# Expert input and output rows stored side by side: one 8 KB gather a choice in place of two of 4 KB, with the expert arithmetic in batches of two rows

### What does this kernel compute?

```python
def one(xb):                                                  # 128 tokens
    q = (xb @ wq).reshape(PEER_BLOCK, PEER_HEADS, 2, PEER_HALF)
    s = jnp.einsum('thpd,hpnd->thpn', q, keys).astype(jnp.float32)
    s_top, i_top = lax.top_k(s, PEER_TOPK)
    cand = s_top[:, :, 0, :, None] + s_top[:, :, 1, None, :]
    cand_idx = i_top[:, :, 0, :, None] * PEER_N_KEYS + i_top[:, :, 1, None, :]
    best, pos = lax.top_k(cand.reshape(PEER_BLOCK, PEER_HEADS, PEER_TOPK * PEER_TOPK), PEER_TOPK)
    idx = jnp.take_along_axis(cand_idx.reshape(...), pos, axis=-1)
    g = jax.nn.softmax(best, axis=-1)
    ue = jnp.take(u_tab, idx, axis=0)
    ve = jnp.take(v_tab, idx, axis=0)
    act = jax.nn.gelu(jnp.einsum('td,thkd->thk', xb, ue).astype(jnp.float32), approximate=False)
    return jnp.einsum('thk,thkd->td', (g * act).astype(ve.dtype), ve)
```

### What does the change do?

The host lays the rows of the two tables side by side, so that one expert is one row of 8 KB, and one gather brings both. There are eight slots of 8 KB a partition in the same memory as the sixteen of 4 KB before. A slot is free when the matmuls on its output row are done. Dots, gelu, weights, diagonals and sums of a unit go in eight batches of two rows; the weights of a batch are made after the dots of the batch behind it. The choice of experts is cut in two: the first part (`choose_lists`) stands in the middle of a unit, the second (`choose_best`) at its end. Parts of the norm at the stage's end move into the last two units, and the loads and stores there wait for other counts.

```diff
-        U_SLOTS = V_SLOTS = DIAGS = 8
-        u_row, v_row = ([room[:].rearrange("p k n -> p (k n)")[:, s * D:(s + 1) * D] for room in rooms for s in range(4)] for rooms in (ring, early))
+        SLOTS = DIAGS = 8
+        BATCH = 2
+        BATCHES = TOPK // BATCH
+        pair_row = [room[:].rearrange("p k n -> p (k n)")[:, s * 2 * D:(s + 1) * 2 * D] for room in (*ring, *early) for s in range(2)]
+        u_row, v_row = [r[:, 0:D] for r in pair_row], [r[:, D:2 * D] for r in pair_row]
...
-                sp.wait_ge(u_used, TOPK * units - U_SLOTS // 2)
+                for b in range(3):
+                    sp.wait_ge(x_done, b + 1)
+                    sp.dma_start(x_to(b), x_tok[:, b, :]).then_inc(stored, 16)
+                sp.wait_ge(v_used, TOPK * units - SLOTS + 2)
                 sp.dma_start(ring[0][:], w_next).then_inc(stored, 16)
-                sp.wait_ge(u_used, TOPK * units)
+                sp.wait_ge(v_used, TOPK * units - SLOTS + 4)
                 for cond in range(2):
                     for j in range(2):
                         sp.dma_start(vec[:, cond, j, :], mod_row(T, l + 1, cond, j)).then_inc(vec_in, 16)
-                for b in range(NB):
+                for b in range(3, NB):
                     sp.wait_ge(x_done, b + 1)
                     sp.dma_start(x_to(b), x_tok[:, b, :]).then_inc(stored, 16)
...
-                def gather(rows, arrived, table, n, s):
-                    slot = s % len(rows)
-                    nc.gpsimd.indirect_dma_start(rows[slot], None, table, bass.IndirectOffsetOnAxis(
-                        ap=index[n % 4][:, s:s + 1], axis=0)).then_inc(arrived[slot], 16)
-
-                for n in range(units + 1):
-                    if n < units:
-                        pool.wait_ge(routed, n + 1)
-                    for s in range(0, TOPK, 2):
-                        if n < units:
-                            if TOPK * n + s >= U_SLOTS:
-                                pool.wait_ge(u_used, TOPK * n + s + 2 - U_SLOTS)
-                            pool.sem_inc(going, 1)
-                            for j in (s, s + 1):
-                                gather(u_row, u_in, T["peer_u"], n, j)
-                        if n:
-                            if TOPK * (n - 1) + s >= V_SLOTS:
-                                pool.wait_ge(v_used, TOPK * (n - 1) + s + 2 - V_SLOTS)
-                            pool.sem_inc(going, 1)
-                            for j in (s, s + 1):
-                                gather(v_row, v_in, T["peer_v"], n - 1, j)
+                def gather(n, s):
+                    slot = s % SLOTS
+                    nc.gpsimd.indirect_dma_start(pair_row[slot], None, T["peer_uv"], bass.IndirectOffsetOnAxis(
+                        ap=index[n % 4][:, s:s + 1], axis=0)).then_inc(uv_in[slot], 16)
+
+                for n in range(units):
+                    pool.wait_ge(routed, n + 1)
+                    for s in range(0, TOPK, BATCH):
+                        if TOPK * n + s >= SLOTS:
+                            pool.wait_ge(v_used, TOPK * n + s + BATCH - SLOTS)
+                        pool.sem_inc(going, 1)
+                        for j in range(s, s + BATCH):
+                            gather(n, j)
...
-                def choose(n):
+                def choose_lists(n):
...
+                    assert step.n == LISTS_STEPS, step.n
+
+                def choose_best(n):
+
+                    step = Steps(dve, dve_steps, n * CHOICE_STEPS + LISTS_STEPS)
                     dve.sem_inc(picking, 1)
...
+                def choose(n):
+                    choose_lists(n)
+                    choose_best(n)
...
-                def normalised(b):
-                    x, h, cond = x_tok[:, b, :], h_new[:, b, :], b // (NB - 1)
+                def normal_rows(b):
+                    x = x_tok[:, b, :]
+                    if b == 0:
+                        dve.wait_ge(gb_in, 32)
                     tail(V.scalar_tensor_tensor(x, x, mv[:, b, 0:1], gb[:, 0, :], ALU.subtract, ALU.mult))
                     V.scalar_tensor_tensor(x, x, root[:, b:b + 1], gb[:, 1, :], ALU.mult, ALU.add).then_inc(x_done, 1)
+
+                def modulated(b):
+                    x, h, cond = x_tok[:, b, :], h_new[:, b, :], b // (NB - 1)
                     dve.wait_ge(x_done, b + 1)
                     tail(V.tensor_tensor(h, x, vec[:, cond, 1, :], ALU.mult))
                     V.tensor_tensor(h, h, vec[:, cond, 0, :], ALU.add).then_inc(h_done, 1)
...
+                def dots(n, j):
+                    for s in range(BATCH * j, BATCH * (j + 1)):
+                        row = u_row[s % SLOTS]
+                        dve.wait_ge(uv_in[s % SLOTS], (l * units + n) * 32 + 16 * (s // SLOTS + 1))
+                        V.tensor_tensor_reduce(out=row, in0=row, in1=ps_h[:], scale=1.0, scalar=0.0, op0=ALU.mult,
+                                               op1=ALU.add, accum_out=dot[n % 2][:, s:s + 1]).then_inc(u_used, 1)
+
+                def weigh(n, j):
+                    at = slice(BATCH * j, BATCH * (j + 1))
+                    dve.wait_ge(gelu_done, BATCHES * n + j + 1)
+                    if j == 0:
+                        V.reciprocal(total[n % 2][:], total[n % 2][:]).then_inc(recip_done, 1)
+                        dve.wait_ge(recip_done, 2 * n + 1)
+                        V.tensor_scalar(soft[n % 2][:], soft[n % 2][:], total[n % 2][:, 0:1], None, ALU.mult).then_inc(recip_done, 1)
+                        dve.wait_ge(recip_done, 2 * n + 2)
+                    V.tensor_tensor(wgt[n % 2][:, at], act_v[n % 2][:, at], soft[n % 2][:, at], ALU.mult).then_inc(w_ready, 1)
+
+                def between(n, j):
+
+                    if n == units - 2:
+                        if j in (2, 4, 6):
+                            again(j // 2 - 1)
+                        if j == 2:
+                            residual(0)
+                        if j == 4:
+                            gather_sum(n - 1)
+                            residual(1)
+                        if j == 6:
+                            residual(2)
+                    elif n == units - 1:
+                        if j == 1:
+                            inverse(0, 0, 3)
+                        if j in (1, 2, 3):
+                            normal_rows(j - 1)
+                        if j == 4:
+                            gather_sum(n - 1)
+                            again(3)
+                        if j == 5:
+                            residual(3)
+                        if j == 6:
+                            again(4)
+                    else:
+                        if j == 3 and n:
+                            gather_sum(n - 1)
+                        if j == 4:
+                            choose_lists(n + 2)
+
                 for n in range(units):
                     h, b = where(n)
                     dve.wait_ge(rows_ready, n + 1)
-                    for s in range(TOPK):
-                        row = u_row[s % U_SLOTS]
-                        dve.wait_ge(u_in[s % U_SLOTS], (l * units + n) * 32 + 16 * (s // U_SLOTS + 1))
-                        V.tensor_tensor_reduce(out=row, in0=row, in1=ps_h[:], scale=1.0, scalar=0.0, op0=ALU.mult,
-                                               op1=ALU.add, accum_out=dot[n % 2][:, s:s + 1]).then_inc(u_used, 1)
-                    dve.wait_ge(gelu_done, n + 1)
-                    V.reciprocal(total[n % 2][:], total[n % 2][:]).then_inc(recip_done, 1)
-                    dve.wait_ge(recip_done, n + 1)
-                    V.scalar_tensor_tensor(wgt[n % 2][:], act_v[n % 2][:], total[n % 2][:], soft[n % 2][:], ALU.mult, ALU.mult).then_inc(w_ready, 1)
-                    if n == 0:
-                        head_low_of(4)
-                        low(1)
+                    for j in range(BATCHES):
+                        dots(n, j)
+                        if n == 0 and j == 1:
+                            head_low_of(4)
+                        if n == 0 and j == 5:
+                            low(1)
+                        if j:
+                            weigh(n, j - 1)
+                            between(n, j)
+                    weigh(n, BATCHES - 1)
                     if n + 2 < units:
-                        choose(n + 2)
-                    if n:
-                        gather_sum(n - 1)
-                    if n == units - 2:
-                        for c in range(3):
-                            again(c)
-                            residual(c)
-                    if n == units - 1:
-                        again(3)
-                        residual(3)
+                        choose_best(n + 2)
                     if b == NB - 1 and h + 2 < PH:
                         low(h + 2)
-                again(NB - 1)
-                dve.wait_ge(u_used, TOPK * units)
+                gather_sum(units - 1)
+                residual(4)
                 dve.wait_ge(vec_in, 64)
```

(85 more changed lines are left out.)

### Where does the old version spend its time?

How to read it: one execution, slowest core, us unless ns; L and a number is a source line. 1 busy time by engine, 2 the same in 40 slices (tenths; PEclk the granted TensorE clock), 3 DMA queues, 4 the chain that set the end, 5 groups by cost and what they waited for, 6 DMA issues and landing times. The chain is left out here.

```text
span 7250.4 us, 96397 instructions
## 1 busy us (share of the span) xinstructions
PE 5815.7 (80%) x37272; PEld 4093.9 (56%) x37272; DVE 4029.4 (56%) x8192; ACT 1884.7 (26%) x3577; POOL 2795.0 (39%) x2937
## 2 busy tenths in 40 slices
PE   7888999796677777777688899987867777777775
PEld 7778998594333333333277799976833333333332
DVE  3664322657666666665636634236576656666666
ACT  1663111322222222212126621124121222122211
POOL 0220000114666666666502200001156666666664
PEclk8999999998999999999889999999989999889898
DMA  4002111427999999999821012123289999999997
GB/s 170 17 32 82 70 70 60 148 102 274 348 351 361 366 358 356 352 359 358 346 76 36 25 70 82 73 80 137 100 313 362 359 347 359 353 356 362 358 360 288
DMA packets 427542, 1646.07 MB, mean 227 GB/s; under 512 B 47920, under 2 KB 70672, under 8 KB 413844
## 3 DMA queue, kind: packets, MB, share of 16 engines
q0 software_dynamic: 368640, 1342.34, 48.7%
q1 hardware_dynamic: 58438, 297.45, 11.0%
HBM read 1624.65 MB, written 17.58 MB: 227 GB/s over the span
## 5 line engine op out<-in xcount | busy, mean ns | idle before, releaser
L1928 PE MATMUL ex_ps_y<-early,peer_small 128*128 128x512 f32 x5120 | 2541.3, 644 | 901.2 <-DMA early<-in_peer_v,ex_index 775.0
L1928 PEld LDWEIGHTS ex_ps_y<-early,peer_small 128*128 128x128 f32 x5120 | 996.6, 204 | 2366.0 <-issue 1210.4
L1785 DVE CUSTOM_DVE_ANT_0 ring<-ring,ex_ps_h 128x1024 f32<-128x1024 f32 x1280 | 1510.6, 1217 | 744.9 <-DMA ring<-in_peer_u,ex_index 615.3
L1624 POOL DMA_INDIRECT early<-in_peer_v,ex_index x1280 | 1224.7, 957 | 805.2 <-issue 357.9
L1624 POOL DMA_INDIRECT ring<-in_peer_u,ex_index x1280 | 1216.8, 951 | 730.2 <-issue 373.1
L1878 ACT ACTIVATE peer_small<-ident,ex_w 128x128 f32<-128x128 f32 x1280 | 440.3, 392 | 1406.9 <-PE ex_ps_y L1928 606.2
L799 POOL TENSOR_TENSOR att_qs<-att_q,ring 128x512 f32<-128x512 f32 x16 | 20.2, 1262 | 1145.1 <-DMA att_lam_in<-in_lam 948.6
L249 PE MATMUL conv_ps<-h_high,conv_wh 128*128 128x320 f32 x1024 | 318.2, 311 | 8.2 <-DVE conv_wl L147 8.2
L1871 ACT ACTIVATE ex_act<-ex_dot 128x16 f32<-128x16 f32 x80 | 17.3, 216 | 1160.2 <-issue 928.1
L249 PE MATMUL conv_ps<-h_low,conv_wh 128*128 128x320 f32 x1024 | 317.6, 310 | 0.0
L249 PE MATMUL conv_ps<-h_high,conv_wl 128*128 128x320 f32 x1024 | 317.6, 310 | 0.0
(11 more groups left out here) (336 smaller groups left out, 12125.6 us busy)
## 6 DMA issues: line engine op xcount, KB each, us to landing
ring<-in_w_in SPq DMA_DIRECT2D x54, 2048.0 KB, 7.6
ring<-in_mod_w SPq DMA_DIRECT2D x26, 2048.0 KB, 8.1
ring<-in_w_branch SPq DMA_DIRECT2D x12, 2048.0 KB, 7.5
ring<-in_peer_u,ex_index POOLq DMA_INDIRECT x1280
early<-in_peer_v,ex_index POOLq DMA_INDIRECT x1280
room<-in_peer_wq SPq DMA_DIRECT2D x14, 1024.0 KB
ring<-in_w_out SPq DMA_DIRECT2D x4, 2048.0 KB, 7.6
ring<-mod_rows SPq DMA_DIRECT2D x16, 512.0 KB, 8.2
```

The lines of the kernel that those rows point to most:

```text
L1624: nc.gpsimd.indirect_dma_start(rows[slot], None, table, bass.IndirectOffsetOnAxis(ap=index[n % 4][:, s:s + 1], axis=0)).then_inc(arrived[s ...
L1785: V.tensor_tensor_reduce(out=row, in0=row, in1=ps_h[:], scale=1.0, scalar=0.0, op0=ALU.mult, op1=ALU.add, accum_out=dot[n % 2][:, s:s + 1] ...
L1928: last = nc.tensor.matmul(ps_y[n % 2][:, c:c + 512], diag[s % DIAGS], v_row[s % V_SLOTS][:, c:c + 512], start=s == 0, stop=s == TOPK - 1)
```

### How long did it take before?

| what | value |
|---|---|
| median of 3 runs | 7213.28 us (7205.77 to 7250.01) |
| the profiled execution: time, span | 7252.1 us, 7250.4 us |
| busy: PE, DVE, ACT, POOL | 80%, 56%, 26%, 39% |
| matmuls of the sums (L1928), 5120 | 2541.3 us, 644 ns each, idle before them 901.2 us, 775.0 of it for a gather of `peer_v` |
| dots (L1785), 1280 | 1510.6 us, 1217 ns each, idle before them 744.9 us, 615.3 of it for a gather of `peer_u` |
| issues of gathers (L1624), 1280 and 1280 | 1224.7 and 1216.8 us, 957 and 951 ns each |
| diagonals (L1878), 1280 | 440.3 us, 392 ns each |
| all traffic | 1646.07 MB, mean 227 GB/s over the span |

### What did the forecast say?

The prediction took the expert stage as bound by its gathers, with DMA engines busy 0.95 of the time. Gains of 70 (idle), 30 (packets) and 15 us (tail) summed to 115 us, so 7100 us, between 6900 and 7380 us.

### Did it help?

The edit cost 0.67% of the run time.

The change makes the kernel a little slower: 7285.44 us median of 11 runs (7252.74 to 7310.75) against 7235.25 us (7205.77 to 7255.4) for the kernel before, a ratio of 1.0067 with a 95% interval of 1.0045 to 1.0089. The profiled execution took 7296.35 us, with a span of 7294.6 us.

A forecast was written before the change was run, and what follows sets the result against it.

The forecast's parts named there:

- half of the DMA engines' idle time: Expert stage: half of the DMA engines' idle 5% was to be won, 0.9 us a unit, 70 us over 80 units.
- 1% less time per byte: Expert stage gathers: 8 KB rows were to save another 1% of 3530 us of packet time, 30 us.
- a shorter tail: End of the expert stage: three blocks' norms were to leave it, about 8 us a layer, 15 us in the sum.
- The slower case: Expert stage: slots held longer, the gather queue drains, 3 us a unit more, 7450 us; slower by over 1% had chance 0.26.
- the queue: Gathers waiting in the expert stage: four of 1.05 MB, 11 us, were to stand queued, where 16 smaller ones held 22 us.
- a unit as 46.2 us: Expert stage: 173 dots in 500 us were counted as 10.8 units of 16, so 46.2 us a unit.
- the full rate, 378 GB/s: Expert stage gathers: 359 GB/s divided by the busy share 0.95, giving 44.4 us for a unit's 16.8 MB.
- GpSimd's issues: Expert stage: GpSimd, busy 30 us of a unit, was no limit, so halving its issues was off the path.

### Why was the prediction wrong?

I forecast 7100 us from three gains: half of the DMA engines' idle time (70 us), 1% less time per byte (30 us), and a shorter tail (15 us). The kernel took 7285 us, 50 us more than before: inside the range of 6900 to 7380 us, but slower where I had said faster. It lies in the range because two effects nearly cancel: in a unit (16 choices for each of 128 tokens) the gather packets took 1.6 us less and the DMA engines idled 2.1 us more, and the end of the stage got longer. The slower case that I named, slots held too long and 7450 us, is what happened, in part.

**The main cause.** The 8 KB rows brought more than I forecast, and the change's new order took it all away, above all because it makes the weights of two rows only after the dots of the next two. A slot, which now holds both halves of an expert, stays held meanwhile: of the 24.0 us from one gather into a slot to the next, it is held for 16.5 us after the row has landed. With the weights made straight after their own dots, and nothing else changed, the kernel took 7029 us (ratio to the kernel before 0.9708, 0.9665 to 0.975), where the change has 1.0067. TensorE's granted clock was 0.90 in the same 500 us of both. With the lag doubled, the ratio was 1.2008. That lag is worth 3.6% here; without it the change would have gained 2.9%.

The lag is not the whole price of the new order. With the lag taken away and two 4 KB gathers a choice in place of one, the kernel still took 2.8% more than the kernel before, 2.6 us more a unit. What remains in that run is the merged slots, whose input half is now held until the sums, the batches of two, the divided choice of experts, and a longer end of the stages (27 us). No run took these apart.

**The idle time of the DMA engines: wrong sign, and the step that failed.** The sum counted half of the 5% idle share as gained, 70 us, and put the longer hold of a slot at nothing. The share went from 0.05 to 0.10 of the steady stretch, by the DMA share, and from 2.8 to 4.9 us a unit, some 170 us more over 80 units. I had counted what left VectorE's path (its waits at the start of a choice did go, 54.1 us in 500 to 0.0), and in the same sum not what came onto the path of a slot. That stood in the slower case alone, and there the queue was wrong too: four gathers, 11 us of transfers, were to stand queued, where 22 us had stood before. In truth a gather landed 5.6 us after its issue before the change and 7.5 us after it. In the kernel before, GpSimd issues a gather each 1.24 us at the fastest and four land in 5.1 us, so the queue never grew to what the slots allow: four gathers of 4 KB rows were in flight in the median when the next was issued. In the change it is two gathers of 8 KB rows, the same bytes; but slots come back late and in bunches, and over 0.5 us without any gather packet stood before 117 of its gathers, where it was 51 in the kernel before (72 of the 80 units). The number of buffers is no queue depth: what counts is how long each is held. A small slip beside it: I took a unit as 46.2 us, from the dots of one window, and over the whole stages it is 48.2 us.

**The cost per byte: right sign, too small.** A 4 KB packet takes 159 ns in the median and one of 8 KB 309 ns, 2.8% less than two. A unit's packets take 42.2 us in place of 43.8, 130 us over 80 units, where I had 30 us. The bound that I took for the full rate, 378 GB/s, was also wrong. In a run that leaves the expert weights out of the sums, so that TensorE need not wait for the dots and slots come free early, the same gathers ran at 415 GB/s and a unit's packets took 40.5 us. I had divided the rate by the busy share, but a packet behind a drained queue counts as busy for longer (389 ns against 323 ns in the change), so idle time that a kernel has makes its busy time look worse too. The Trainium skill says, on its page "DMA: Bandwidth & Descriptors", section "Where 436 GB/s comes from", that an HBM limit of some 358 GB/s a core binds such transfers. In the section "Measured" it says that one core alone reached 425 GB/s with 16 MB, and that about 358 GB/s is what each of two cores gets when both stream. The runs here agree with the second section and not with the first as a limit: this core moved 415 GB/s while it ran alone.

**GpSimd's issues: called off the path, and nearer to it than I said.** I took GpSimd's 30 us of busy time a unit as far from 46 us. With the 0.30 us between two issues, 32 of them are 39.7 us. With all else of the change kept and two 4 KB gathers a choice put back, the ratio was 1.0437 with the lag and 1.0281 without it. One gather a choice in place of two was worth 3.7% and 5.7%, more than what the lag cost. How this splits between packets and issues stays open: without the lag, the packets account for 3.0 of the 6.1 us a unit, and GpSimd still waited 73.9 of 500 us for slots.

**The tail: wrong sign.** I expected 8 us less a layer, as three blocks' norms leave it. From the last landing to the stage's end it is 43.8 and 42.7 us in place of 26.7 and 27.7, 32 us in all, which is most of the 50 us by which the change is slower. It is a smaller cost than the lag's, and it is read from the traces and was not tried by itself. This is the end of the first layer's stage in the change (start us, us, engine, line):

```profile
3616.99 1.22 DVE L1795 CUSTOM_DVE_ANT_0 early<-early,ex_ps_h 128x1024 f32<-128x1024 f32 x1
...
3618.36 1.26 ACT L1928 ACTIVATE peer_small<-ident,ex_w 128x128 f32<-128x128 f32 x4
...
3618.80 7.13 PE L1989 MATMUL ex_ps_y<-early,peer_small 128*128 128x512 f32 x16 [1.17 <-ACT peer_small L1928]
...
3625.97 1.22 DVE L1727 TENSOR_TENSOR main<-main,ex_ps_y 128x1024 f32<-128x1024 f32 x1 [7.32 <-PE ex_ps_y L1989]
...
3632.76 1.22 DVE L1765 TENSOR_TENSOR main<-room,ring 128x1024 f32<-128x1024 f32 x1
...
3657.50 1.23 DVE L147 TENSOR_TENSOR h_low<-ex_ps_h,h_high 128x1024 fp32r<-128x1024 f32 x1 [1.98 <-ACT h_high L1955]
```

and of the kernel before:

```profile
3608.66 19.15 PE L1928 MATMUL ex_ps_y<-early,peer_small 128*128 128x512 f32 x44 [0.57 <-DMA early<-in_peer_v,ex_index]
...
3613.55 1.23 DVE L1753 TENSOR_TENSOR main<-room,ring 128x1024 f32<-128x1024 f32 x1
...
3627.84 1.22 DVE L1720 TENSOR_TENSOR main<-main,ex_ps_y 128x1024 f32<-128x1024 f32 x1 [1.75 <-PE ex_ps_y L1928]
...
3650.31 1.22 DVE L147 TENSOR_TENSOR h_low<-ex_ps_h,h_high 128x1024 fp32r<-128x1024 f32 x1 [2.05 <-ACT h_high L1890]
```

Before, the last gathers brought output rows only, whose weights were long made, and VectorE did three blocks of norm and modulation (from 3610.9 to 3626 us) while they came. Behind the last sum it had 23.7 us left (3627.84 to 3651.5). In the change the last row needs dot, gelu, weight, diagonal and sum after it has landed, so the sums end 11.0 us after the last landing, where it was 3.0 us. The modulation rows lie in slots of `ring`; SyncE issued their load at 3617.80, when the sums of those slots were done, and the program has all five modulations behind the last sum: 32.8 us (3625.97 to 3658.7).

### What carries over to other kernels?

When two kinds of buffer are merged into one, the merged buffer lives as long as the longer chain behind it; write down its round (issue to landed, landed to free) before counting what the larger transfer saves. A software lag of one batch that hides a wait of 0.2 us (21.3 us over 91 weights) can hold buffers for the arrival of a further batch: 4.8 us in the timeline, 2.7 us of held time in the mean, and 3.6% of the kernel. Release first, hide second. And a busy share below 1 doesn't give the full rate by division, since transfers behind a drained queue are slower too.

### What did the runs show of the hardware that I had not expected?

- A gather packet of 8 KB took 309 ns and one of 4 KB 159 ns in the median, the same in all runs that kept the queue in part filled (312 ns when it never ran empty). At 16 engines that is 424 and 412 GB/s.
- The mean of a packet follows the idle time of the queue: 316 ns with no idle time, 322 ns with 2.6 us a unit, 330 ns with 4.9 us, 344 ns with 21.6 us.
- From the issue of a gather on GpSimd to its first packet it took at least 1.63 us, and 4.2 us in the median of the change. For gathers that met an empty queue the median is 1.64 us; 0.94 us of it is the instruction on GpSimd. The Trainium skill's page "DMA: Bandwidth & Descriptors", section "Anatomy of one DMA", gives about 2.0 us of fixed cost a transfer, most of it behind the last byte. Here the larger part lies ahead, as the trace dates the packets: at least 1.63 us before the first, and 1.0 us in the median from the end of the last to a dot that had waited for it.
- The granted TensorE clock in the same 500 us of the stage was 1.00 where slots came free early, 0.90 in the change and 0.81 with a lag of two (1162, 1020 and 746 matmuls in the window). 1.00 is 2.4 GHz; the others are means of stretches at 2.4 and at 1.2 GHz. The count of matmuls alone does not order the runs: the kernel before had 0.94 with 1017, and the change without its lag 0.90 with 1049.
